# A shared expert's products split by token halves, the first ones issued inside the mixer's tail, and the first expert's weights rounded before the routing counts are ready

## The chip, the cores and the metric

One Trainium2 chip, one of its cores. A core has TensorE for products, VectorE and ScalarE for elementwise work, GpSimd (which here clears buffers and issues the indirect transfers) and SyncE (which issues the plain transfers). The metric is the time of one execution on the device in microseconds. Before the change it is 2189.88 us, the median of 3 runs (2187.87 to 2192.24).

## The reference

Two transformer blocks over 512 tokens of width 1024. The first block is a token mixer (a gated linear recurrence in both directions, a chunked spatial gate, two branches, an output product) followed by a mixture of experts; the second is attention and retention followed by a wide MLP. What matters here is the seam between the mixer of the first block and its mixture of experts:

```python
x_lat = x_lat + gt1 * rms_norm(y_lat, g_post_mix[l])
h2_lat = (rms_norm(x_lat, g_pre_ffn[l]) * (1.0 + sc2) + sh2).reshape(B * T, D)
scores = jax.nn.sigmoid((h @ w_router).astype(jnp.float32))   # then 4 of 8 groups, 8 of 64 experts
return acc[:N] + swiglu(h, w_sh_gu, w_sh_down)                # acc: the routed experts' weighted outputs
```

`swiglu(h, w_sh_gu, w_sh_down)` is the shared expert: `h @ w_sh_gu` is 512 tokens by 1024 times 1024 by 512 (256 gate columns and 256 up columns). It depends on `h` alone, not on the routing.

## The kernel before

The kernel is one program with five engine queues and orders written out by hand; each stage is a block that all engines leave together, and semaphores order the work inside a block. The mixer (`mixer`) and the mixture of experts (`moe`) are two such blocks, one behind the other.

**The mixer's tail on TensorE.** The output product `y` is made in 8 items `("y", c, tp)`: four column blocks `c`, two pairs `tp` of token tiles of 128. The items go round four PSUM banks; `("y",0,1)` is in bank 3, `("y",1,1)` in bank 0, `("y",2,1)` in bank 1, `("y",3,1)` in bank 2. VectorE and ScalarE normalize each tile into `h2` (lines 1096 to 1118). `turn_rows(t)` transposes the tile `t` of `h2` into banks 4 to 7 (line 1370), from which ScalarE (line 735) and VectorE (line 1124) copy it into `HT`, the transposed activations of 8 slices of 128 features by 512 tokens. Tiles 0 and 1 are turned between items of `y`; tiles 2 and 3 come behind `logits(0)` and `logits(1)`, the router's products of the first two tiles (line 1376). `logits(2)` ends the block for TensorE. `logits` of the last tile is the first thing TensorE does in the next block (line 2158). The router's products all go to bank 3.

**The start of the mixture of experts.** ScalarE takes the sigmoid of the logits (line 1739), VectorE picks groups and experts in a chain of small operations (lines 1912 to 1944, `mask_ready`) and goes on to routing weights and tables. TensorE then needs the mask for the ranks: running counts of tokens over tiles (lines 2178, 2180) and totals for each expert (line 2182), `ranks_done`. From these VectorE makes position tables and counts (lines 1964 to 1967, `tables_ready`, `cnt_ready`), then one-hot rows for each expert (line 1971). `find(0, o)` on TensorE (line 2190) multiplies the one-hots with token numbers and weights, VectorE makes indices of the product (lines 1980 to 1982), and GpSimd gathers the expert's token rows by an indirect transfer (line 1668). `turn(0, 0)` transposes the gathered rows (line 2199), ScalarE rounds them (line 1759) and VectorE takes the rest (line 2005), and `gate_up` starts the first expert (lines 2211 to 2215).

The shared expert's gate and up products are four units `shared_gate_up(m)` (line 2170): weights of 128 columns `m`, all 512 tokens, summed over 8 slices in bank `m`, in plain 32-bit floats. TensorE runs a product of this type as two instructions, so a unit is 16 instructions of 512 columns. Unit 0 stands ahead of the ranks, unit 1 behind them, unit 2 between `find(0,1)` and `find(0,2)`, unit 3 behind that. The weights of units 0 and 1 are `shared_first`, loaded in the mixer (line 466), those of units 2 and 3 come into the ring as the block's first large transfer (line 1607). `sh_full` counts finished units: ScalarE takes the SiLU of banks 0 and 1 (line 1744), VectorE multiplies with banks 2 and 3 (line 2066). SyncE issues the fourth gate-up load of the experts only at `sh_full` 4, since it overwrites the ring (line 1614), and GpSimd clears two buffers over `HT` then (line 1718).

**The first expert's weights.** Each expert's gate-up weights are rounded by ScalarE (`w_high`, line 1751) and the rest is taken by VectorE (`w_rest`, line 1997). For expert 0 ScalarE first waits for `cnt_ready` (line 1841), then does `w_high(0,0)`. VectorE does `shared_hidden(0)`, `w_rest(0,0)`, `shared_hidden(1)`, `x_rest(0,0)` in this order.

Of the kernel before, what the change touches and what calls it, by code (L numbers as in the profile page):

```python
# [25 lines left out]
P = 128  # L26
TOK, CTX, D = 512, 256, 1024
KD = D // P
# [176 lines left out]
def unit_ready(eng, s_unit, n):  # L205
    eng.wait_ge(s_unit[(n - U_MIX) % RING], 16)
# [7 lines left out]
def mixer(nc, sem, banks, mem, dram, s_unit, x, ctx_in, stream, rows, cols, const1, w_spatial, w_router):  # L214
# [7 lines left out]
    def grid(a, outer):  # L222
        return a.rearrange("p (a b) -> p a b", a=outer)
# [47 lines left out]
    HT = grid(mem["HT"][:, :], KD)  # L271
# [28 lines left out]
    def bank_free(pe, key):  # L300

        n = it.number[key]
        if n >= NBANK:
            _, by, count = it.order[n - NBANK]
            pe.wait_ge(freed_by[by], count)
# [4 lines left out]
    def item_read(key):  # L310

        _, by, count = it.order[it.number[key]]
        return freed_by[by], count
# [10 lines left out]
    s = {n: sem(n) for n in names}  # L324
# [5 lines left out]
    n = 0  # L330
# [26 lines left out]
    def turned_rows(t, q, width):  # L357

        b = grid(banks[4 + q][:, :], 2)
        return b[:, :, 256 - width:256] if t % 2 else b[:, :, 0:width]  # L360
# [17 lines left out]
    with nc.Block() as block:  # L378
# [777 lines left out]
        def _(pe):  # L1156
            mm = nc.tensor.matmul
# [36 lines left out]
            def full(key):  # L1194
                return bank_of(key)
# [4 lines left out]
            for n in range(U_ADAC):  # L1200
                pe.wait_ge(s_ada[ADA_SLOT[n] - 2], 16 * (1 + ADA_SLOT[:n].count(ADA_SLOT[n])))
                bank_free(pe, ("ada", n))
                w = grid(raw[ADA_SLOT[n]], KD)
                for k in range(KD):
                    last = mm(full(("ada", n))[0:2, 0:256], CSC[:, k, :], w[:, k, :], start=(k == 0), stop=(k == KD - 1))
# [4 lines left out]
            for c in range(16):  # L1210
                last = nc.tensor.transpose(full(("adaT",))[:, 2 * c:2 * c + 2], ADAR[0:2, P * c:P * (c + 1)],
                                           ident[0:2, 0:2])
# [103 lines left out]
            for r in range(8):  # L1316
# [3 lines left out]
                   stop=True).then_inc(s_full, 1)  # L1320
# [12 lines left out]
            for h in range(4):  # L1333
                bank_free(pe, ("aT", h))
                for t in range(NT):
                    last = nc.tensor.transpose(full(("aT", h))[:, t * P:(t + 1) * P], O[:, t, h * P:(h + 1) * P], ident)
# [28 lines left out]
            def turn_rows(t):  # L1365
                pe.wait_ge(s["h2_ready"], t + 1)
                for k in range(KD):
                    if t == 3 and k % 2 == 0:
                        pe.wait_ge(s["ht_act"], 3 + k // 2)
                    last = nc.tensor.transpose(turned_rows(t, k // 2, P)[:, k % 2, :], H2[:, t, k * P:(k + 1) * P], ident)  # L1370
                    if k % 2:
                        last.then_inc(s["ht_full"], 1)

            def logits(t):
                for k in range(KD):
                    mm(LOGITS[:, NE * t:NE * (t + 1)], HT[:, k, t * P:(t + 1) * P], WR[:, k, :], start=(k == 0),
                       stop=(k == KD - 1))
# [10 lines left out]
            pe.wait_ge(*item_read(("y", 0, 1)))  # L1388
            for t in range(2):
                logits(t)  # L1390
            turn_rows(2)
            turn_rows(3)
            logits(2)


def moe(nc, sem, banks, mem, dram, s_unit, s_feed, stream, experts, rows, hand, then):
# [10 lines left out]
    def grid(a, outer):  # L1407
        return a.rearrange("p (a b) -> p a b", a=outer)

    X = grid(mem["X"][:, :], NT)  # L1410
    HT = grid(mem["HT"][:, :], KD)
# [7 lines left out]
    at = [2 * GU + 2 * DN]  # L1419
# [75 lines left out]
    def unit(n):  # L1495
        return mem["shared_first"][:, :] if n == LOADU[0] else mem["ring"][:, (n - U_MIX) * UNIT:(n - U_MIX + 1) * UNIT]
# [8 lines left out]
    s = {n: sem("moe_" + n) for n in names}  # L1505
# [8 lines left out]
    def after(eng, name, i, o, c, k=1):  # L1514

        value = k * o + c + (4 * k) * i
        if not isinstance(value, int) or value > 0:
            eng.wait_ge(s[name], value)
# [57 lines left out]
    def woven_block(eng, i, u, done, first, later, ordinary):  # L1576

        count = eng.value_load(CNT[0:1, index(i, u)])
        with eng.If(count <= P):
            ordinary(i, u)  # L1580
        with eng.If(count > P):
            first(i, u, eng.snap(done[0]), eng.snap(done[1][u % 2]))
            counted(eng, i, u, done)
            with eng.If(count > 2 * P):
                with eng.Fori(2, 4) as b:
                    with eng.If(count > P * b):
                        later(i, u, eng.snap(done[0]), eng.snap(done[1][u % 2]))
                        counted(eng, i, u, done)
# [12 lines left out]
    with nc.Block() as block:  # L1601
# [133 lines left out]
        def _(act):  # L1735
# [10 lines left out]
            def w_high(i, o):  # L1746

                act.wait_ge(s_gu[o % 4], 16 * (o // 4 + 1) + 16 * i)
                after(act, "gu_begun", i, o, 0)
                for h in range(2):  # L1750
                    nc.scalar.activation(WH[o % 2][h], guslot[o % 4][:, HALF * h:HALF * (h + 1)], ACT.Copy).then_inc(  # L1751
                        s["w_high"], 1)

            def x_high(i, o):

                after(act, "t_done", i, o, 1)
                after(act, "gu_done", i, o - 2, 1)
                for h in range(2):
                    nc.scalar.activation(XGH[o % 2][:, 4 * h:4 * h + 4, :], grid(banks[h][:, :], 4), ACT.Copy).then_inc(
                        s["xg_high"], 1)  # L1760
# [72 lines left out]
            def body(i, u):  # L1833
# [4 lines left out]
                    x_high(i, u + 1)  # L1838
                woven_block(act, i, u, done, first_further, later_further, ordinary)

            act.wait_ge(s["cnt_ready"], 1)
            w_high(0, 0)
            x_high(0, 0)
            over_experts(act, body)
            last_out(LAST, 3, 0)
# [307 lines left out]
        def _(pe):  # L2153
            mm = nc.tensor.matmul
            done = counters(pe, "pe")

            for k in range(KD):
                last = mm(mem["logits"][:, NE * (NT - 1):NE * NT], HT[:, k, (NT - 1) * P:NT * P], WR[:, k, :],
                          start=(k == 0), stop=(k == KD - 1))
            last.then_inc(s["logits_done"], 1)  # L2160

            def shared_gate_up(m):

                n = LOADU[m // 2]
                unit_ready(pe, s_unit, n)
                if mem["logits"] is banks[m]:
                    pe.wait_ge(s["scores_ready"], 1)
                w = unit(n).rearrange("p (k c) -> p k c", k=KD)
                for k in range(KD):
                    last = mm(banks[m][:, :], w[:, k, (m % 2) * P:(m % 2 + 1) * P], HT[:, k, :],  # L2170
                              start=(k == 0), stop=(k == KD - 1))
                last.then_inc(s["sh_full"], 1)

            shared_gate_up(0)
            pe.wait_ge(s["mask_ready"], 1)
            for t in range(NT):
                o = banks[5][:, NE * t:NE * (t + 1)]
# [3 lines left out]
            for q in range(NT):  # L2181
                last = mm(banks[6][:, 0:NE], ONES, MSK[:, q, :], start=(q == 0), stop=(q == NT - 1))
            last.then_inc(s["ranks_done"], 1)

            def find(i, o):

                after(pe, "onehot", i, o, 1)
                after(pe, "idx_ready", i, o - 1, 1)
                for t in range(NT):
                    last = mm(banks[6][:, 0:4], ONEHOT[o % 2][:, t, :],  # L2190
                              R[:, t, index(i, o), :].rearrange("p a c -> p (a c)"),
                              start=(t == 0), stop=(t == NT - 1))
                last.then_inc(s["idx_done"], 1)
# [132 lines left out]
            def body(i, u):  # L2326
# [6 lines left out]
                    find(i, u + 3)  # L2333
                woven_block(pe, i, u, done, first_further, later_further, ordinary)

            shared_gate_up(1)
            pe.wait_ge(s["tables_ready"], 1)
            pe.wait_ge(s["cnt_ready"], 1)
            find(0, 0)
            find(0, 1)  # L2340
            shared_gate_up(2)
            find(0, 2)
            shared_gate_up(3)
            pe.wait_ge(s["sh_act"], 2)
            turn(0, 0)
            pe.wait_ge(s["sh_dve"], 2)
# [1120 lines left out]
```

## Time and profile before

| | us |
|---|---|
| median of 3 runs | 2189.88 (2187.87 to 2192.24) |
| profiled execution, span from first to last instruction | 2187.0 |
| TensorE busy in it | 2090.0 (96%) |
| VectorE, ScalarE, GpSimd busy | 1216.7, 962.7, 240.2 |

No time of its own is given for the profiled execution beside its span; the span is 2.9 us under the median of the runs, and inside their spread. The times of a row are microseconds from the start of the span. A matmul's own duration contains its latency, so neighbouring matmuls overlap: what one of them costs is read from the distance between starts. PEclk is the granted TensorE clock: 1.00 is 2.4 GHz, 0.50 is 1.2 GHz.

### The profile page before, as it was taken

What the parts mean: (1) busy time and instruction counts of PE and PEld (TensorE: products, weight loads), DVE (VectorE), ACT (ScalarE), POOL (GpSimd) and SP (SyncE); (2) the same over time, 40 slices, a digit from 0 to 9 for tenths busy, and PEclk for the clock granted to TensorE, in tenths of its full rate; (3) what the DMA queues carried; (4) which work ended last, traced back from release to release, by engine and by line L of the source; (5) the groups of instructions that cost most, each with busy time, mean ns of one, the idle gap of its engine ahead of it and who ended that gap; (6) DMA issues with size and microseconds to landing.
All of it is one profiled execution on the core that took longest, in us unless ns stands there. A gap on an engine that the chain in (4) does not pass through costs nothing.

```text
span 2187.0 us, 32763 instructions
## 1 busy us (share of the span) xinstructions
PE 2090.0 (96%) x12066; PEld 1683.1 (77%) x12067; DVE 1216.7 (56%) x2089; ACT 962.7 (44%) x1349; POOL 240.2 (11%) x217
## 2 busy tenths in 40 slices
PE   8999989998999899999999999999999999999998
PEld 4788977888567667666666766988888898899898
DVE  4859577455666556666556666356653244423433
ACT  4347375223366456666545664334332224312322
POOL 0004022000122132222213220000000000000000
PEclk9999999998999999999999999999999999999999
DMA  9921111264589678999978985311122213222221
GB/s 355 295 96 59 56 42 65 90 245 161 231 319 336 254 263 326 328 336 333 328 268 314 344 278 210 112 59 59 39 78 96 96 61 123 97 97 82 92 97 58
DMA packets 76666, 392.51 MB, mean 179 GB/s; under 512 B 16321, under 2 KB 32833, under 8 KB 46049
## 3 DMA queue, kind: packets, MB, share of 16 engines
q1 hardware_dynamic: 57506, 357.33, 43.7%
q0 software_dynamic: 19008, 33.22, 6.3%
q8 instruction: 87, 1.43, 0.3%
q14 instruction: 65, 0.53, 0.1%
HBM read 384.03 MB, written 42.48 MB: 195 GB/s over the span
## 4 chain that ended last, share of the span: by engine, by line
PE 55%; DMA 11%; DVE 4%; issue 3%; ACT 2%; POOLq 0%; DVEq 0%; SPq 0%; ACTq 0%; POOL 0%
PE bank L3294 16%; PE bank L2233 5%; DMA moe_work<-h_rows,moe_work 5%; DMA ffn_sums<-moe_work 5%; PE bank L2977 3%; PE bank L2979 3%; PE bank L2978 3%; PE bank L2211 3%; PE bank L2215 3%; PE bank L2214 3%; PE bank L2962 2%; PE bank L2964 2%; PE bank L2963 2%; PE bank L2199 2%; PE bank L2170 1%
## 5 line engine op out<-in xcount | busy, mean ns | idle before, releaser
L2579 DVE TENSOR_TENSOR b_w_rest<-ring,b_w_high 128x2048 fp32r<-128x2048 f32 x63 | 144.4, 2292 | 181.0 <-ACT b_w_high L2574 180.6
L2233 PE MATMUL bank<-moe_work 128*128 128x512 f32 x512 | 239.2, 608 | 0.3
L2211 PE MATMUL bank<-moe_gu_high,moe_x_high 128*128 128x512 f32 x512 | 206.9, 404 | 10.2 <-DVE moe_x_rest L2005 4.4
L1997 DVE TENSOR_TENSOR moe_gu_rest<-moe_work,moe_gu_high 128x2048 fp32r<-128x2048 f32 x64 | 143.8, 2289 | 126.9 <-ACT moe_gu_high L1751 126.9
L1997 DVE TENSOR_TENSOR moe_gu_rest<-ring,moe_gu_high 128x2048 fp32r<-128x2048 f32 x64 | 143.8, 2289 | 125.9 <-ACT moe_gu_high L1751 122.7
L2215 PE MATMUL bank<-moe_gu_high,moe_x_rest 128*128 128x512 f32 x512 | 201.5, 393 | 0.0
L2214 PE MATMUL bank<-moe_gu_rest,moe_x_high 128*128 128x512 f32 x512 | 200.9, 392 | 0.0
L2574 ACT ACTIVATE b_w_high<-ring 128x2048 fp32r<-128x2048 f32 x63 | 120.5, 1913 | 177.2 <-PE bank L3294 126.7
L2978 PE MATMUL bank<-b_w_rest,b_h_high 128*128 128x256 f32 x608 | 172.2, 283 | 0.0
L2233 PEld LDWEIGHTS bank<-moe_work 128*128 128x128 f32 x512 | 93.0, 192 | 92.2 <-issue 90.7
L1772 ACT ACTIVATE moe_work<-bank,moe_work 128x512 f32<-128x512 f32 x124 | 78.6, 685 | 187.3 <-PE bank L2233 119.7
L2977 PE MATMUL bank<-b_w_high,b_h_high 128*128 128x256 f32 x544 | 157.1, 289 | 2.2 <-DVE b_h_rest L2609 1.1
L2979 PE MATMUL bank<-b_w_high,b_h_rest 128*128 128x256 f32 x544 | 154.6, 284 | 0.0
L3294 PE MATMUL bank<-b_w_high,hidden_high 128*128 128x256 f32 x512 | 144.9, 283 | 0.0
L3294 PE MATMUL bank<-b_w_rest,hidden_high 128*128 128x256 f32 x512 | 144.6, 283 | 0.0
L3294 PE MATMUL bank<-b_w_high,hidden_rest 128*128 128x256 f32 x512 | 143.5, 280 | 0.0
L2211 PEld LDWEIGHTS bank<-moe_gu_high,moe_x_high 128*128 128x128 f32 x512 | 96.2, 188 | 33.6 <-issue 10.5
L1751 ACT ACTIVATE moe_gu_high<-ring 128x2048 fp32r<-128x2048 f32 x64 | 119.2, 1921 | 4.0 <-PE bank L2211 4.0
L1751 ACT ACTIVATE moe_gu_high<-moe_work 128x2048 fp32r<-128x2048 f32 x64 | 119.2, 1919 | 2.8 <-PE bank L2211 2.7
L1677 POOL DMA_INDIRECT ffn_sums<-moe_work x62 | 103.9, 1676 | 130.9 <-ACT moe_work L1772 77.8
L2978 PEld LDWEIGHTS bank<-b_w_rest,b_h_high 128*128 128x128 f32 x608 | 116.1, 191 | 0.2
L1668 POOL DMA_INDIRECT moe_work<-h_rows,moe_work x64 | 69.3, 1084 | 405.1 <-DVE moe_work L1982 394.4
(505 smaller groups left out, 4993.0 us busy)
## 6 DMA issues: line engine op xcount, KB each, us to landing
ring<-in_stream_dram SPq DMA_DIRECT2D x105, 1024.0 KB, 4.9
moe_work<-in_experts_dram SPq DMA_DIRECT2D x32, 2048.0 KB
moe_work<-in_experts_dram SPq DMA_DIRECT2D x64, 1024.0 KB
ring<-in_experts_dram SPq DMA_DIRECT2D x32, 2048.0 KB
X<-in_stream_dram SPq DMA_DIRECT2D x16, 512.0 KB, 8.1
mixer_work<-in_stream_dram SPq DMA_DIRECT2D x16, 512.0 KB, 6.6
X<-in_x_dram SPq DMA_DIRECT2D x8, 512.0 KB, 8.9
ffn_sums<-mixer_work SPq DMA_DIRECT2D x8, 512.0 KB, 4.9
```

The lines of the kernel that those rows point to most:

```text
L1751: nc.scalar.activation(WH[o % 2][h], guslot[o % 4][:, HALF * h:HALF * (h + 1)], ACT.Copy).then_inc(s["w_high"], 1)
L1997: v.tensor_tensor(WL[o % 4][h], guslot[o % 4][:, HALF * h:HALF * (h + 1)], WH[o % 2][h], ALU.subtract).then_inc(s["w_rest"], 1)
L2211: first = mm(banks[2][:, :], xh[:, k, :], wh[h][:, c], start=(k == 0), stop=False)
L2214: mm(banks[2][:, :], xh[:, k, :], wl[h][:, c], start=False, stop=False)
L2215: last = mm(banks[2][:, :], xl[:, k, :], wh[h][:, c], start=False, stop=(k == KD - 1))
L2233: product = mm(banks[bank + j][:, :], HDT[o % 2][:, k, :], w[:, k, 512 * j:512 * (j + 1)], start=(k == 0), stop=(k == 1))
L2574: nc.scalar.activation(high_at(u), raw(u), ACT.Copy).then_inc(s["w_high"], 1)
L2579: nc.vector.tensor_tensor(WL[u % FEED], raw(u), high_at(u), ALU.subtract).then_inc(s["w_rest"], 1)
L2977: mm(out, HH[:, k, at], high[:, k, :], start=(k == 0), stop=False)
L2978: mm(out, HH[:, k, at], rest[:, k, :], start=False, stop=False)
L2979: last = mm(out, HL[:, k, at], high[:, k, :], start=False, stop=(k == KD - 1))
L3294: ins = mm(bank, a, b, start=(first and i == 0), stop=(final and i == 2))
```

## The change

Three edits.

1. In the mixer's tail, between `logits(1)` and `turn_rows(2)`, TensorE computes the first two token tiles (256 of the 512 columns) of unit 0 and the first four of the eight slices of the same half of unit 1; the other four slices come between `turn_rows(3)` and `logits(2)`. Ahead of them stand waits for the weights `shared_first` and for the reading of the items in banks 0 and 1.
2. In the mixture of experts a unit is two halves of 256 columns, each of 16 instructions. Ahead of the ranks stand the second halves of units 0 and 1 and the first half of unit 2; behind the ranks the second half of unit 2; the two halves of unit 3 stand around `find(0,2)`. `sh_full` is raised at second halves alone.
3. ScalarE does `w_high(0,0)` ahead of its wait for `cnt_ready` instead of behind it.

```diff
             for t in range(2):
                 logits(t)
+            def shared_ahead(m, first, last):
+                w = grid(mem["shared_first"][:, :], KD)
+                for k in range(first, last):
+                    mm(banks[m][:, 0:2 * P], w[:, k, m * P:(m + 1) * P], HT[:, k, 0:2 * P], start=(k == 0),
+                       stop=(k == KD - 1))
+
+            pe.wait_ge(s_unit[0], 16)
+            pe.wait_ge(*item_read(("y", 1, 1)))
+            shared_ahead(0, 0, KD)
+            pe.wait_ge(*item_read(("y", 2, 1)))
+            shared_ahead(1, 0, KD // 2)
             turn_rows(2)
             turn_rows(3)
+            shared_ahead(1, KD // 2, KD)
             logits(2)
...
+            w_high(0, 0)
             act.wait_ge(s["cnt_ready"], 1)
-            w_high(0, 0)
             x_high(0, 0)
...
-            def shared_gate_up(m):
+            def shared_gate_up(m, half):
...
-                w = unit(n).rearrange("p (k c) -> p k c", k=KD)
+                w, at = unit(n).rearrange("p (k c) -> p k c", k=KD), slice(2 * P * half, 2 * P * (half + 1))
                 for k in range(KD):
-                    last = mm(banks[m][:, :], w[:, k, (m % 2) * P:(m % 2 + 1) * P], HT[:, k, :],
+                    last = mm(banks[m][:, at], w[:, k, (m % 2) * P:(m % 2 + 1) * P], HT[:, k, at],
                               start=(k == 0), stop=(k == KD - 1))
-                last.then_inc(s["sh_full"], 1)
+                if half:
+                    last.then_inc(s["sh_full"], 1)
 
-            shared_gate_up(0)
+            shared_gate_up(0, 1)
+            shared_gate_up(1, 1)
+            shared_gate_up(2, 0)
             pe.wait_ge(s["mask_ready"], 1)
...
-            shared_gate_up(1)
+            shared_gate_up(2, 1)
             pe.wait_ge(s["tables_ready"], 1)
             pe.wait_ge(s["cnt_ready"], 1)
             find(0, 0)
             find(0, 1)
-            shared_gate_up(2)
+            shared_gate_up(3, 0)
             find(0, 2)
-            shared_gate_up(3)
+            shared_gate_up(3, 1)
```

## Rows read from the trace of the kernel before

**Rows 1.** Busy time by stretch: seam and experts; columns: us, engines' busy us, PEclk, DMA.

```profile
538.40:579.20 40.80, 38.31 (x129) 21.37 (x129) 23.34 (x115) 9.03 (x10) 6.97 (x36) 0.92 0.63 251
579.20:1315.00 735.80, 708.51 (x3035) 494.80 (x3036) 457.41 (x903) 425.82 (x520) 178.76 (x130) 1.00 0.86 307
```

**Rows 2.** Timeline of TensorE, mixer's tail to the block's end; start, duration, operation, idle.

```profile
521.53 3.68 PE L1376 MATMUL bank<-const,HT 128*128 128x64 f32 x32
529.43 1.97 PE L1370 MATMUL bank<-const,h 128*128 128x128 f32 x8 [4.22 <-DVE h L1118]
532.27 1.97 PE L1370 MATMUL bank<-const,h 128*128 128x128 f32 x8 [0.87 <-DVE h L1118]
534.03 2.76 PE L1376 MATMUL bank<-const,HT 128*128 128x64 f32 x16
538.77 3.21 PE L2158 MATMUL bank<-const,HT 128*128 128x64 f32 x16 [1.98 <-PEq L192]
```

**Rows 3.** The same timeline, start of the experts' block.

```profile
541.77 9.23 PE L2170 MATMUL bank<-HT,shared_first 128*128 128x512 f32 x16
550.84 0.55 PE L2178 MATMUL bank<-moe_work,const 128*128 128x64 f32 x4
...
553.91 7.08 PE L2170 MATMUL bank<-HT,shared_first 128*128 128x512 f32 x16
...
562.25 7.11 PE L2170 MATMUL bank<-HT,ring 128*128 128x512 f32 x16
...
569.56 7.11 PE L2170 MATMUL bank<-HT,ring 128*128 128x512 f32 x16
576.51 1.04 PE L2199 MATMUL bank<-const,moe_work 128*128 128x128 f32 x8
579.20 0.48 PE L2211 MATMUL bank<-moe_gu_high,moe_x_high 128*128 128x512 f32 x1 [1.65 <-DVE moe_x_rest L2005]
```

**Rows 4.** Busy time and granted clock of two stretches.

```profile
529.40:531.40 2.00, 1.97 (x8) 1.57 (x8) 1.90 (x4) 1.36 (x4) 0.00 (x0) 0.50 0.59 244
...
546.10:576.50 30.40, 29.92 (x100) 15.71 (x99) 18.19 (x69) 4.79 (x4) 2.29 (x2) 1.00 0.61 251
```

**Rows 5.** Timeline of TensorE in the second block: plain 32-bit products of 256 columns.

```profile
1451.93 3.97 PE L3009 MATMUL bank<-b_qaT_kaT 64*128 64x256 f32 x16
...
1538.02 1.89 PE L3068 MATMUL bank<-b_VR,b_scratch 128*128 128x256 f32 x8
1539.75 1.03 PE L3079 MATMUL bank<-b_VR,b_KR 128*128 128x256 f32 x4
```

**Rows 6.** Timeline of TensorE: tiles 0 and 1 turned at full clock.

```profile
514.13 1.91 PE L1370 MATMUL bank<-const,h 128*128 128x128 f32 x16
```

**Rows 7.** Timeline of VectorE: last tile of h2, mask, tables, first index, first weights' rest.

```profile
530.93 1.28 DVE L1118 SCALAR_TENSOR_TENSOR h<-h,sums,adarow 128x1024 f32<-128x1024 f32 x1
...
549.67 0.43 DVE L1944 TENSOR_TENSOR moe_work<-moe_work 128x256 f32<-128x256 f32 x1
...
555.49 0.42 DVE L1964 SCALAR_TENSOR_TENSOR moe_work<-bank,moe_work 128x256 f32<-128x256 f32 x1
...
561.51 0.15 DVE L1982 TENSOR_TENSOR moe_work<-bank,moe_work 128x1 int32<-128x1 f32 x1
...
570.19 4.50 DVE L1997 TENSOR_TENSOR moe_gu_rest<-moe_work,moe_gu_high 128x2048 fp32r<-128x2048 f32 x2
```

**Rows 8.** Timeline of ScalarE and GpSimd: first weights rounded, first gather's issue.

```profile
561.52 3.70 ACT L1751 ACTIVATE moe_gu_high<-moe_work 128x2048 fp32r<-128x2048 f32 x2
...
562.73 1.28 POOL L1668 DMA_INDIRECT moe_work<-h_rows,moe_work  x1 [20.92 <-DVE moe_work L1982]
```

**Rows 9.** Busy time by stretch: the DMA engines behind the first two gathers.

```profile
566.00:568.00 2.00, 2.00 (x6) 0.85 (x5) 0.00 (x0) 0.00 (x0) 0.00 (x0) 1.00 0.37 109
568.00:570.00 2.00, 2.00 (x9) 1.12 (x8) 0.53 (x1) 0.00 (x0) 0.00 (x0) 1.00 0.00 0
```

**Rows 10.** The chain that ended last, experts' stage: its longest gather; start, us.

```profile
1074.70 19.29 DMA moe_work<-h_rows,moe_work
```

## The prediction, made before the changed kernel ran

> **What bounds the kernel now.** I read four views in this order: busy time by stretch, the timeline of TensorE over the seam between mixer and experts, that of VectorE and GpSimd there, and the chain that ended last. The first says that TensorE works in 38.3 of the 40.8 us between the blocks' border and the first expert's product, and in 708.5 of 735.8 us of the experts [rows 1]: what is taken from TensorE in the seam should count, if nothing else is late next. The timeline shows two other things. In the mixer's tail TensorE stands idle for 4.22 us ahead of `turn_rows(2)` and 0.87 us ahead of `turn_rows(3)`, each time for a tile of `h2` from VectorE [rows 2]; and behind the first idle time it runs at the lower clock [rows 4]. In the experts' block it goes from unit to unit: unit 0 from 541.77, ranks from 550.84, unit 1 from 553.91, two finds, unit 2 from 562.25, a find, unit 3 from 569.56, the turn at 576.51, the first expert at 579.20 [rows 3]. There the waits are small: the mask is there at 550.1 (549.67 + 0.43) [rows 7], just when unit 0 ends.
>
> **Prices.** At full clock unit 2 or 3 with a find or the turn behind it takes 562.25 to 569.56 or 569.56 to 576.51; the second is 6.95, of which 6.9 is the unit (16 instructions of 512 columns) [rows 3]. Half a unit has 16 instructions of 256 columns. The nearest row is L3068, plain 32-bit and 128 by 256: 8 starts from 1538.02 to 1539.75, 0.216 us each [rows 5]. The dear end is L3009, (3.97 - 0.38) / 15 = 0.24, with 64 rows and waits of its own inside [rows 5]; the cheap end is half of 0.43, 0.215. I take 0.216, the same shape: 16 of them are 3.46 us, half a unit costs half of a unit, and the weights, loaded twice as often, stay hidden. A transpose at full clock is (1.91 - 0.27) / 15 = 0.11 us [rows 6], a router instruction (3.68 - 0.28) / 31 = 0.11 us [rows 2].
>
> **Edit 1, the mixer's tail.** `logits(1)` is issued out at 525.1 (521.53 + 32 x 0.11). The three waits put in should be over by then: the two items were finished ahead of the last item of `y`, which itself is done at 521.5, and the weights are issued before any item of the last token pair. If one were late, everything on TensorE to the block's end would stand behind it, but only what outlasts the 4.22 us of idle time would count. 24 instructions take 5.2 us, to 530.3. This is 0.9 later than `turn_rows(2)` began (529.43), but at full clock its 8 transposes take 0.9 and not the 1.97 of [rows 2], so it ends at 531.2, as before (531.4). `turn_rows(3)` cannot start before its tile: 530.93 + 1.28 = 532.2 [rows 7]. Then come 8 transposes (0.9, to 533.1), 8 products (1.7, to 534.9) and `logits(2)` (16 x 0.11 = 1.8, to 536.7). Before, the block's last product ended at 534.03 + 2.76 = 536.8 [rows 2]. So 6.9 us of products are put into the tail and the end stands still: 5.1 us of idle time and 2.8 us that the lower clock cost pay for them. The sum of this edit on the border is -0.1, bounds: -0.1, and with 0.24 an instruction +0.7. If the tile of `h2` came earlier this cover would be gone and all 6.9 would lie on the path; VectorE is busy from 523.8 to 532.2 without a stop, so it won't.
>
> **Edit 2, the experts' block.** Of 4 units 3 are left, as 6 halves: 4 x 6.9 - 6 x 3.46 = -6.8 us, if TensorE stays the bound to the turn. The order inside: ahead of the ranks are now three halves, one more than before. Ranks start at 550.84 + 3.46 = 554.3 and end 3.07 later (550.84 to 553.91) at 557.4. VectorE came to the tables at 555.49 with the ranks long there [rows 7]; now it waits 1.9 us and has counts at 557.4 + 1.1 = 558.5 (before 556.5). First one-hot 559.4. TensorE does the second half of unit 2 meanwhile; from a unit's start to the next with two finds between is 8.34 before (553.91 to 562.25), now 8.34 - 6.9 + 3.46 = 4.9, to 562.3, the very time it was. So the ranks' delay is hidden by the half unit, with 1.4 us to spare. Half of unit 3 and a find: 7.31 - 3.44 = 3.9, to 566.2; the other half, to 569.7; the turn there instead of at 576.51: -6.8.
>
> Who is late next? Four candidates. The gather's rows: index at about 561.8 as before (561.51 + 0.15), issue at 562.7 [rows 8], and the DMA engines have moved both gathers by 568.0 [rows 9]; they are needed at 569.7, 1.7 us to spare. VectorE: its first `shared_hidden` can follow at 563.5, since `sh_full` 3 is there at 560.8, and `w_rest(0,0)` takes 4.5 [rows 7], to 568.8, ahead of `shared_hidden(1)` at 569.8. Weights of units 2 and 3 are wanted 3 us earlier than by the old order; issued at 538.8, they were never seen to be late, but their landing under load is the thinnest cover, and 1 us is what it might cost. SyncE's fourth load and GpSimd's clearing hang on `sh_full` 4 and move up with it, onto DMA engines that stand at 0 from 568 [rows 9].
>
> **Edit 3.** `w_high(0,0)` moves from behind the counts to behind the SiLU of bank 1, about 551 to 555 (3.70 us [rows 8]). Its reader `w_rest(0,0)` starts at 563.5 at the earliest; left in place it would end at 558.5 + 3.7 = 562.2, also in time. Worth 0; it would cost something only if it slowed VectorE's small operations between 551 and 555.5, and there are 1.9 us in hand. Behind it on ScalarE waits only `x_high(0,0)`, which is due at 570.
>
> **Sum.** -6.8 - 0.1 = -6.9 us at 579.20. What follows is triggered by TensorE's progress (loads by begun or done experts), so the whole chain moves with it. Span 2187.0 - 6.9 = 2180.1; against the median, 2189.88 - 6.9 = 2183.0.
>
> **Rivals.**
> 1. *The clock falls in the tail all the same.* TensorE still has a gap of 1.0 us between the two turns, with transposes on both sides. For it: after the 4.22 us gap the rows stand at 0.50 through both turns [rows 4], and transposes did not bring it back. Against it: at 514 eight plus eight transposes stood among products without a fall [rows 6], and 5.2 us of dense products now lie ahead. Price: behind the gap lie 4.4 us of work at full clock; wholly at half they cost 3.5 more (`logits(2)` was half slow already: 2.76), I take half of it, 1.7. Then -5.2, 2184.7.
> The Trainium skill (TensorE: Matmul & The Clock Gate, Part 4: PE-mode transpose) says that transposes do not count as activity for the clock as products do; by that rule the stretch from 530.3 to 533.1 is quiet and the time is the rival's 2184.7, otherwise 2183.0.
> 2. *The experts' stage takes part of it back.* It is near another bound: DMA engines at 0.86 [rows 1], single gathers of 19.3 us on the chain [rows 10]. If such a transfer rather than TensorE's start sets a stretch, up to half of the gain, 3.4 us, is lost: 2186.5, or the stage shuffles by as much either way. Against it: no load is issued by a clock, each hangs on an expert's progress.
> 3. *Slower: the gather becomes the wait of the seam.* The mechanism is edit 2's delay of the ranks: if find(0,0), its index and the gather come late or the gather lands under load, TensorE stands at `turn(0,0)`. In the experts a gather takes up to 19.3 us [rows 10]; issued at 562.9 it would land at 582, 5.6 later than the turn was: 2189.88 + 5.6 = 2195.5. It decides against the change from a landing at 576.5 on. Against it: the loads issued at the block's start were through by 564 and the rows show the engines at 0.37 and then 0 [rows 9].
> 4. *The change saves nothing there*: the new halves run at 0.24. Then +2.4 in the seam, +0.7 in the tail, -3.8 in all: 2186.1.
>
> **How the numbers follow.** Forecast 0.58, rival 1 0.14, rival 2 0.13, rival 3 0.05, rival 4 0.04; the remaining 0.06 is for the experts' stage coming out slower than before by its own scatter. A measurement of this kernel can tell 0.2%, 4.4 us, from no change. Faster by that: the forecast, rival 1 and a third of the others that end near 2185.5, 0.76. Within it: 0.16. Slower: 0.08. The likeliest time is 2183.0; the runs of before spread over 4.4 us, so its own range is 2181 to 2185, and with rivals 1, 2 and 4 it is 2180.0 to 2187.0.
>
> **What would show it.** In the changed profile: 24 products of 256 columns from 525.1 at PEclk 1.00, `turn_rows(3)` at 532.2, the block's end near 536.8; ranks at 554.3; the turn at 569.7 without a wait for the gather; the first expert at 572.3. If the granted clock is 0.50 in 532 to 536, rival 1 holds; if the wait ahead of L2199 names the gather, rival 3; if the first expert is at 572.3 and the last one's end has not moved by 6.9, rival 2. The prediction is wrong if the products don't start ahead of 529, or if the border moves by more than 1 us.

## The result

The changed kernel took 2184.87 us (median of 16 runs, 2180.03 to 2192.71) beside 2191.26 us for the kernel before in the same measurement; the ratio is 0.9978, 95% interval 0.9968 to 0.9987, that is 4.8 us less (2.8 to 7.0). The two medians lie further apart, 6.4 us; the ratio goes by all the runs and not by the medians, and it is what this text goes by where it gives a difference with an interval. It was measured twice more, beside the experiments: 0.9971 (0.9956 to 0.9986) and 0.9980 (0.9966 to 0.9994). The three ratios give about -5.2 us (the differences of the three pairs of medians -5.5) where -6.9 was forecast. Single runs of one kernel lie up to 17 us apart, so the small terms below are read from profiles and not from times.

The profiled execution has a span of 2179.2 us. The lines of the changed kernel are numbered a little higher: L1396 is `shared_ahead`, L2172 the router's last product, L2184 `shared_gate_up`, L2195 to L2199 the ranks, L2207 the finds, L2216 the turn and L2228 the first product of an expert. First its tail of the mixer on the timeline of TensorE (start, duration, operation, idle before it and what ended it), which answers to [rows 2]:

```profile
526.27 3.68 PE L1376 MATMUL bank<-const,HT 128*128 128x64 f32 x32
529.79 5.40 PE L1396 MATMUL bank<-HT,shared_first 128*128 128x256 f32 x24
535.02 1.04 PE L1370 MATMUL bank<-const,h 128*128 128x128 f32 x8
537.02 1.09 PE L1370 MATMUL bank<-const,h 128*128 128x128 f32 x8 [0.95 <-DVE h L1118]
537.95 1.89 PE L1396 MATMUL bank<-HT,shared_first 128*128 128x256 f32 x8
539.67 1.89 PE L1376 MATMUL bank<-const,HT 128*128 128x64 f32 x16
543.52 2.60 PE L2172 MATMUL bank<-const,HT 128*128 128x64 f32 x16 [1.95 <-PEq L192]
```

Everything is 4.7 us later than in the first profile, on code that is the same in both up to the first line; that is scatter of the stages ahead. Counted from there, the tail is 543.52 - 526.27 = 17.25 us, and it was 538.77 - 521.53 = 17.24. The products (line 1396) fill the 4.22 us of waiting, the 0.95 us ahead of tile 3 is left, the two turnings take 1.04 and 1.09 us instead of 1.97, and the last router products 1.89 instead of 2.76. The granted clock says why, by stretches as in [rows 4] (us, engines' busy us, PEclk, DMA):

```profile
529.80:535.00 5.20, 5.20 (x26) 4.56 (x26) 4.99 (x8) 2.71 (x6) 0.00 (x0) 1.00 0.01 6
537.90:543.00 5.10, 3.67 (x26) 3.32 (x24) 0.66 (x2) 0.38 (x1) 0.00 (x0) 1.00 0.23 93
545.00:548.00 3.00, 3.00 (x11) 2.64 (x11) 0.64 (x4) 1.67 (x2) 1.59 (x19) 0.50 0.72 256
548.50:572.80 24.30, 23.83 (x131) 21.44 (x130) 20.38 (x101) 4.91 (x4) 4.27 (x2) 1.00 0.87 358
```

It is at 2.4 GHz through the whole tail, where it was at 1.2 GHz from the end of the first idle time to the middle of the last router products. Then the start of the experts' block, answering to [rows 3]:

```profile
545.91 8.21 PE L2184 MATMUL bank<-HT,shared_first 128*128 128x256 f32 x32
553.96 3.62 PE L2184 MATMUL bank<-HT,ring 128*128 128x256 f32 x16
557.41 0.55 PE L2195 MATMUL bank<-moe_work,const 128*128 128x64 f32 x4
...
560.48 3.67 PE L2184 MATMUL bank<-HT,ring 128*128 128x256 f32 x16
563.80 0.69 PE L2207 MATMUL bank<-selected,onehot 128*128 128x4 f32 x4
564.97 0.58 PE L2207 MATMUL bank<-selected,onehot 128*128 128x4 f32 x4 [0.47 <-DVE moe_work L1996]
565.40 3.70 PE L2184 MATMUL bank<-HT,ring 128*128 128x256 f32 x16
568.75 0.69 PE L2207 MATMUL bank<-selected,onehot 128*128 128x4 f32 x4
569.30 3.70 PE L2184 MATMUL bank<-HT,ring 128*128 128x256 f32 x16
572.84 1.04 PE L2216 MATMUL bank<-const,moe_work 128*128 128x128 f32 x8
575.60 0.51 PE L2228 MATMUL bank<-moe_gu_high,moe_x_high 128*128 128x512 f32 x1 [1.72 <-DVE moe_x_rest L2019]
```

From the border (the start of the router's last product, 543.52) to the turn of the first expert's rows it is 29.3 us, and it was 576.51 - 538.77 = 37.7. There is no wait in it but the 0.47 us for the first index, as before (0.48). The ranks stand at border + 13.9 instead of + 12.1, and what follows does not feel it. Part of the 8.4 us is the clock and not the work: behind the border it was at 1.2 GHz for 3.4 us here and for 6.8 in the first profile of before (see the next section and e12). The other engines, in pieces of their own timelines, answering to [rows 7, 8]:

```profile
554.46 0.42 DVE L1958 TENSOR_TENSOR moe_work<-moe_work 128x256 f32<-128x256 f32 x1
560.76 0.43 DVE L1978 SCALAR_TENSOR_TENSOR moe_work<-bank,moe_work 128x256 f32<-128x256 f32 x1 [0.48 <-PE bank L2199]
567.28 4.50 DVE L2011 TENSOR_TENSOR moe_gu_rest<-moe_work,moe_gu_high 128x2048 fp32r<-128x2048 f32 x2
```

```profile
556.32 3.71 ACT L1765 ACTIVATE moe_gu_high<-moe_work 128x2048 fp32r<-128x2048 f32 x2 [1.57 <-DMA moe_work<-in_experts_dram]
```

```profile
565.88 1.28 POOL L1682 DMA_INDIRECT moe_work<-h_rows,moe_work  x1 [19.30 <-DVE moe_work L1996]
567.47 2.99 POOL L1682 DMA_INDIRECT moe_work<-h_rows,moe_work  x1 [0.31 <-issue]
```

VectorE now waits 0.48 us for the ranks (2.08 in e12, where the spell at 1.2 GHz is the long one; 1.9 was forecast), the first weights are rounded 7.2 us earlier than VectorE wants them, and the first gather is issued at border + 22.4 (before + 24.0), 7 us ahead of the turn.

The experts' stage in one row, against the second of [rows 1]:

```profile
575.60:1309.70 734.10, 706.54 (x3042) 496.16 (x3043) 457.20 (x903) 425.01 (x520) 178.37 (x130) 1.00 0.87 308
```

### The profile page after: what moved, and what is told of

The parts are those of the page before. It is cut to its first block, busy times and chain, and to the rows that moved or that the text cites. A ratio compares the mean times of both kernels' runs of the same rounds, so it can differ in the third digit from the quotient of the medians.

```text
span 2179.2 us, 32893 instructions
## 1 busy us (share of the span) xinstructions
PE 2083.3 (96%) x12130; PEld 1692.7 (78%) x12131; DVE 1216.8 (56%) x2089; ACT 961.3 (44%) x1349; POOL 241.9 (11%) x217
## 4 chain that ended last, share of the span: by engine, by line
PE 56%; DMA 10%; DVE 4%; issue 3%; ACT 2%; POOLq 0%; DVEq 0%; SPq 0%; ACTq 0%; POOL 0%
PE bank L3311 16%; DMA ffn_sums<-moe_work 8%; PE bank L2250 6%; PE bank L2994 3%; PE bank L2228 3%; PE bank L2996 3%; PE bank L2995 3%; PE bank L2232 3%; PE bank L2231 3%; PE bank L2979 2%; PE bank L2980 2%; PE bank L2981 2%; PE bank L2216 1%; DVE moe_gu_rest L2011 1%; PE bank L2184 1%
## 5 line engine op out<-in xcount | busy, mean ns | idle before, releaser
L2228 PE MATMUL bank<-moe_gu_high,moe_x_high 128*128 128x512 f32 x512 | 207.5, 405 | 12.8 <-issue 6.1
L2228 PEld LDWEIGHTS bank<-moe_gu_high,moe_x_high 128*128 128x128 f32 x512 | 96.6, 189 | 34.8 <-issue 11.3
```

Of the source, the lines that this page charges most:

```text
L2228: first = mm(banks[2][:, :], xh[:, k, :], wh[h][:, c], start=(k == 0), stop=False)
```

## The stages over all profiles

Each profile was cut at five points on TensorE's timeline: the first router product of the mixer's tail, the border, the turn, the first product of the first expert, and the last product of that kind (L2211 before, L2228 after) of the last expert. "Behind" is the rest of the span. The last column says from when to when, counted from the border, the granted clock was 1.2 GHz; a start ahead of the border means that it had not come back since the idle time of the tail.

| kernel | tail | border to turn | first to last expert | behind | at 1.2 GHz, from the border |
|---|---|---|---|---|---|
| before | 17.2 | 37.7 | 737.4 | 870.4 | +0.5 to +7.3 |
| before again (e11) | 18.0 | 37.6 | 735.3 | 872.5 | -10.6 to +6.5 |
| changed | 17.2 | 29.3 | 733.9 | 869.7 | +1.2 to +4.6 |
| changed (e1) | 17.3 | 29.3 | 741.6 | 868.9 | +1.1 to +4.5 |
| changed (e12) | 17.3 | 31.0 | 731.4 | 869.4 | +0.4 to +7.2 |
| e2, six slices | 16.4 | 29.3 | 735.7 | 871.5 | +1.9 to +5.3 |
| e3, four halves more | 17.2 | 44.8 | 736.0 | 871.7 | +0.5 to +7.3 |
| e4, halves in place | 18.0 | 38.1 | 735.2 | 869.3 | -13.3 to +7.2 |
| e5, four halves ahead | 17.3 | 36.3 | 736.9 | 869.1 | +0.4 to +7.2, +24.3 to +31.1 |
| e6, two halves ahead | 17.2 | 31.0 | 740.9 | 871.4 | +0.9 to +7.7 |
| e7, first weights back | 17.2 | 31.0 | 735.0 | 869.3 | +0.3 to +7.2 |
| e8, no products in the tail | 18.0 | 30.8 | 738.7 | 869.1 | -10.6 to +6.4 |
| e9, six slices, four behind the turn | 16.4 | 28.6 | 744.3 | 870.4 | +1.9 to +5.3 |
| e10, sixteen halves more | 17.2 | 86.2 | 746.0 | 871.1 | +0.3 to +7.2 |

The unaltered changed kernel has both lengths of the spell, 3.4 us in two of its profiles and 6.8 in the third. In all the profiles with products in the tail the spell is the short one where the clock fell 1.1 us or more behind the border, and the long one where it fell 0.9 us or less behind it.

## The experiments

Theory: TensorE bounds the seam, so what leaves it there is gained; what is put into the tail is paid for by idle time and by the clock; the later stages pass a shift on. The main rival: the experts' stage, near the limit of its transfers, takes part of it back.

**e1 and e12: the changed kernel unaltered, twice.**

> The changed kernel unaltered, beside the three others of this call. My theory: of the seam's 9.2 us less between border and turn in the first profile (37.7 before, 29.3 after), 6.8 us are the two half units that left, the rest (1.6 to 1.7) is that the clock stood at 1.2 GHz for 3.4 us instead of 6.8 us behind the border, which is chance; so this profile shows a border-to-turn time of 29.3 or of 31.0 us, the tail (first router product to border) 17.2 again, and the time against the kernel before is -4.5 to -7 us. Rival (the experts' stage takes part back): seam shorter by 6.8 or more again, but the stage from the first expert's first product to the last one's is longer than 737.4 us by 2 us or more.

> The changed kernel unaltered, beside e9 and e10. Theory: -5 to -7 us against the kernel before, tail 17.2, border to turn 29.3 or 31.0.

2186.93 us (12 runs) and 2185.51 us (12 runs), 6.4 and 4.4 us under the kernel before by their ratios, the second a little less than expected. The tail is 17.3 both times, border to turn 29.3 and 31.0. (The difference of the first two profiles is 8.4 us; the 9.2 in the text of e1 is a slip.) The split holds: with 6.8 us at 1.2 GHz on either side it is 37.74 (576.51 - 538.77) against 30.98 (571.84 - 540.86), 6.8 us for the two halves that left; 1.7 us more go with the shorter spell. The rows of e12, on TensorE's timeline:

```profile
540.86 3.28 PE L2172 MATMUL bank<-const,HT 128*128 128x64 f32 x16 [1.98 <-PEq L192]
...
571.84 1.04 PE L2216 MATMUL bank<-const,moe_work 128*128 128x128 f32 x8
```

The stage of the experts was 741.6 in e1 and 731.4 in e12, so one profile of either kernel says nothing on the rival.

**e4: halves at the old places.**

```diff
-            shared_gate_up(0)
+            shared_gate_up(0, 0)
+            shared_gate_up(0, 1)
...
```

> The kernel before with each shared unit made as two halves of 256 columns at the unit's old place, nothing moved. Theory: 16 instructions of 256 columns cost 3.46 us, half of 6.9, so the border to turn time stays at 37.7 us (or 36.0 with the shorter spell at 1.2 GHz) and the time is that of the kernel before. Rival (the doubled weight loads cost): at 0.24 us an instruction it is 3.1 us more, 40.8 us.

2193.17 us, ratio 1.0003 (0.9988 to 1.0018). On TensorE's timeline, units 2 and 3 as halves:

```profile
569.83 7.15 PE L2170 MATMUL bank<-HT,ring 128*128 128x256 f32 x32
576.63 0.69 PE L2192 MATMUL bank<-selected,onehot 128*128 128x4 f32 x4
577.18 7.15 PE L2170 MATMUL bank<-HT,ring 128*128 128x256 f32 x32
584.17 1.04 PE L2201 MATMUL bank<-const,moe_work 128*128 128x128 f32 x8
```

577.18 to 584.17 is 6.99 us for 32 instructions of 256 columns, and 6.95 for 16 of 512 in [rows 3]. The split costs nothing and 0.24 us an instruction is refuted. Border to turn is 38.1, with the clock down until border + 7.2. A version with the halves at their old places is no faster than the kernel before, so it is the moving that gains.

**e8: the tail without its products.** The first halves of units 0 and 1 are left out of the computation.

```diff
             pe.wait_ge(s_unit[0], 16)
             pe.wait_ge(*item_read(("y", 1, 1)))
-            shared_ahead(0, 0, KD)
             pe.wait_ge(*item_read(("y", 2, 1)))
-            shared_ahead(1, 0, KD // 2)
...
-            shared_ahead(1, KD // 2, KD)
```

> The changed kernel with the products ahead of and behind the turning of tiles 2 and 3 left out of the mixer's tail (its waits stay), so the first token halves of units 0 and 1 are not computed. Theory: these 6.9 us of products cost nothing where they stand; first router product to border stays 17.2 us, the idle time of 4.2 and 0.9 us is back and with it a spell at 1.2 GHz ahead of the border; everything behind the border is as in the changed kernel. Rival (they cost part of their time): the tail is shorter than 17.0 us and the whole as much faster.

2188.46 us, ratio 0.9988 (0.9971 to 1.0005). The tail on TensorE's timeline and its clock:

```profile
531.54 1.94 PE L1370 MATMUL bank<-const,h 128*128 128x128 f32 x8 [4.30 <-DVE h L1118]
534.29 1.97 PE L1370 MATMUL bank<-const,h 128*128 128x128 f32 x8 [0.81 <-DVE h L1118]
536.05 3.51 PE L1376 MATMUL bank<-const,HT 128*128 128x64 f32 x16
541.52 3.64 PE L2169 MATMUL bank<-const,HT 128*128 128x64 f32 x16 [1.96 <-PEq L192]
```

```profile
530.70:541.50 10.80, 7.21 (x32) 6.67 (x33) 4.29 (x8) 3.13 (x10) 0.00 (x0) 0.51 0.23 97
541.50:547.00 5.50, 5.48 (x21) 5.14 (x22) 1.40 (x14) 2.89 (x4) 2.84 (x32) 0.50 0.70 244
```

With 6.9 us less to do the tail is not shorter but longer, 18.0 us: the clock goes down in the idle time and does not come back until 6.4 us behind the border. The same is seen in the kernel before in e11 and in e4; only the first profile of before had it back at 535.8. So the products in the tail are free, and in three of four profiles without them TensorE was 0.7 us worse off.

**e2: two slices more ahead of tile 2.**

```diff
-            shared_ahead(1, 0, KD // 2)
+            shared_ahead(1, 0, 6)
...
-            shared_ahead(1, KD // 2, KD)
+            shared_ahead(1, 6, KD)
```

> Six instead of four slices of unit 1's first half stand ahead of the turning of tile 2, two instead of four behind that of tile 3. Theory: the tail is bounded by TensorE from router product to border but for the 0.95 us of waiting for tile 3 of h2; two slices more (4 x 0.216 = 0.86 us) fill it, so the tail is 16.4 instead of 17.2 us, tile 3 is turned at once when it comes, and the kernel is 0.9 us faster than the changed one, too little for the times. Rival (VectorE's and ScalarE's copies of tile 2, later by 0.86 us, hold back the turning of tile 3): the wait moves behind the first transposes of tile 3 and the tail stays at 17.2.

2183.08 us, ratio 0.9959 (0.9940 to 0.9979). On TensorE's timeline:

```profile
528.73 6.26 PE L1396 MATMUL bank<-HT,shared_first 128*128 128x256 f32 x28
534.83 2.22 PE L1370 MATMUL bank<-const,h 128*128 128x128 f32 x16
536.89 1.03 PE L1396 MATMUL bank<-HT,shared_first 128*128 128x256 f32 x4
```

The 16 transposes of both tiles stand in one group, with hardly a gap (2.22 us, of which 1.9 is work); the tail is 16.4, 0.9 less, as expected. The rival (the copies hold tile 3 back) is refuted.

**e5 and e6: four or two halves ahead of the ranks.**

```diff
             shared_gate_up(2, 0)
+            shared_gate_up(2, 1)
             pe.wait_ge(s["mask_ready"], 1)
...
-            shared_gate_up(2, 1)
             pe.wait_ge(s["tables_ready"], 1)
```

In e6 the other way round, `shared_gate_up(2, 0)` too stands behind the ranks:

```diff
-            shared_gate_up(2, 0)
             pe.wait_ge(s["mask_ready"], 1)
...
+            shared_gate_up(2, 0)
             shared_gate_up(2, 1)
```

> The changed kernel with both halves of unit 2 ahead of the ranks (four halves instead of three), none directly behind them. Theory: ranks come 3.46 us later still, and behind them TensorE has nothing until VectorE has made counts, tables and the first one-hot (about 2 us after the ranks) and then waits for the first index; of the 3.46 us only 1.4 were to spare, so border to turn grows by 1.5 to 2.5 us over the changed kernel's 29.3 (31.0 with a longer spell at 1.2 GHz). Rival (the gather lands late as well): the wait ahead of the turn names the gather and the growth is over 3 us.

> The changed kernel with two halves ahead of the ranks and both halves of unit 2 behind them. Theory: the order of the halves around the ranks costs nothing as long as a half stands behind them, the sum on TensorE is the same, so border to turn stays 29.3 us (31.0). Rival (mask_ready becomes the wait): the ranks would start at border + 9 or so, before the mask is there at border + 11.3, TensorE idles up to 2 us, and border to turn grows by as much; that would be the reason for three halves ahead.

e5: 2192.26 us, ratio 1.0009 (0.9994 to 1.0024), the whole gain gone. Border to turn is 36.3, 5.3 us over e12 with the same spell behind the border, more than twice what was expected. Its timeline and clock:

```profile
563.21 0.98 PE L2208 MATMUL bank<-selected,onehot 128*128 128x4 f32 x4 [2.18 <-DVE onehot L1985]
...
565.51 5.87 PE L2184 MATMUL bank<-HT,ring 128*128 128x256 f32 x16
```

```profile
562.00:563.00 1.00, 0.00 (x0) 0.00 (x0) 0.96 (x6) 0.00 (x0) 0.00 (x0) 1.00 0.84 360
...
566.00:567.00 1.00, 1.00 (x4) 0.74 (x3) 1.00 (x5) 0.00 (x0) 0.81 (x1) 0.50 0.00 0
```

2.18 us of idle time for the one-hot is what was foreseen. At the end of it the clock falls to 1.2 GHz once more, from 563.1 to 569.9, and the half unit takes 5.87 us instead of 3.70. The wait gives some 2.1 of the 5.3 us, the clock the rest. Neither the gather nor the mask was the wait. e6: 2187.64 us, ratio 0.9988 (0.9970 to 1.0006), border to turn 31.0, as e12: two halves ahead are as good as three while the spell at 1.2 GHz is the long one, since then the ranks stand at border + 12.1 anyway. Whether the mask would be late with the short spell was not seen. So the order around the ranks has a free place and an edge: one half more costs 5.3 us.

**e7: the first weights rounded behind the counts again.**

```diff
-            w_high(0, 0)
             act.wait_ge(s["cnt_ready"], 1)
+            w_high(0, 0)
```

> The changed kernel with w_high(0,0) behind the wait for the counts again. Theory: worth nothing; ScalarE rounds from about counts to counts + 3.7 us, VectorE's w_rest(0,0) starts at border + 23.8 in both, border to turn and border to first expert stay as in the changed kernel (29.3 and 32.1). Rival (it matters): w_rest(0,0) starts later and the first expert's product comes more than 2.8 us behind the turn.

2187.67 us, ratio 0.9983 (0.9966 to 1.0001). ScalarE's timeline has it at border + 19.9:

```profile
559.61 3.71 ACT L1765 ACTIVATE moe_gu_high<-moe_work 128x2048 fp32r<-128x2048 f32 x2 [7.06 <-DVE moe_work L1981]
```

It ends at 563.3 and `w_rest(0,0)` starts at 565.1. Border to turn 31.0 and turn to first expert 2.8 are those of e12. Edit 3 is worth nothing.

**e3 and e10: a delay put in.** The product of half a unit made 4 and 16 more times into bank 3 ahead of the real one.

```diff
             find(0, 2)
+            for _ in range(4):              # e10: 16
+                shared_again()              # 16 instructions of 256 columns
             shared_gate_up(3, 1)
```

> The changed kernel with the product of half a unit made four more times (into bank 3, overwritten again by the real one) ahead of the last half unit, nothing else: 64 instructions of 256 columns, 13.8 us more on TensorE ahead of the first expert. Theory (what the seam loses or gains is passed on whole by the experts' stage): border to turn 29.3 + 13.8 = 43.1 us (or 44.8), the stage of the experts unchanged at 734 to 738 us, the time 13.8 us over the changed kernel's, so about +8 us against the kernel before. Rival (the experts' stage is held by transfers and gives back part of a shift): the stage is shorter by several us than in the changed kernel, and the time is only 5 to 9 us over the changed kernel's.

> The changed kernel with the product of half a unit made sixteen more times ahead of the last half unit: 256 instructions of 256 columns, 55.3 us. Theory (the later stages pass a shift on whole): the time is 55.3 us over the changed kernel's run beside it, within 2 us. Rival (the experts' stage gives back a share): e3 gave 11.5 of 13.8 us; at that share it is 46 us over.

e3: 2198.17 us, ratio 1.0027 (1.0012 to 1.0041); border to turn 44.8, that is 31.0 + 13.8. e10: 2241.21 us, ratio 1.0222 (1.0202 to 1.0243); border to turn 86.2. Against the changed kernel (median of all 40 runs 2185.5) they are 12.7 and 55.7 us over, for 13.8 and 55.3 put in; by the ratios, each against the changed kernel measured beside it, 12.3 and 53.0, some 5 us either way in e10 with its 5 runs. A share of the kind that would turn 6.9 into 5.2 us, three quarters, would leave 42 of the 55.3. So a shift is passed on whole, and the rival as it was put, a stage set by transfers rather than by TensorE's start, is refuted. A loss of one or two us that does not grow with the shift is not excluded by it.

**e11: the kernel before, a second profile.**

> The kernel before, for a second profile. Theory: first router product to border 17.2 to 17.9 us, border to turn 37.7 (36.0 with the short spell at 1.2 GHz), first to last expert's first product within 734 to 742 us, the scatter that the changed kernel and its variants show. Rival (the change lengthens the experts' stage): it is at 736 us or below again, as in the first profile and in e4, while the changed kernel's variants average 737.8.

2190.3 us, ratio 0.9993 (0.9977 to 1.0009). Tail 18.0, border to turn 37.6, experts 735.3. With e4 the unmoved order has 737.4, 735.3 and 735.2 in the experts' stage; the 11 profiles of the changed kernel and its variants average 738.2, from 731.4 to 746.0. The difference of 2.2 us is about what three values against a scatter of 4.5 leave open, and it comes from the variants: the three profiles of the changed kernel as it is (733.9, 741.6, 731.4) average 735.6, the three with the old order 736.0. Nor do the profiles show a loss from the first router product to the end of the span: 1652.9, 1659.9 and 1651.8 us for the changed kernel, 1665.4, 1666.1 and 1663.2 (e4) for the old order.

**e9: a version for use.** e2, and the last four slices of unit 3 behind `turn(0,0)`, in the wait for the rounded rows.

```diff
-            shared_gate_up(3, 1)
+            shared_gate_up(3, 1, 0, KD // 2)
             pe.wait_ge(s["sh_act"], 2)
             turn(0, 0)
-            pe.wait_ge(s["sh_dve"], 2)
+            shared_gate_up(3, 1, KD // 2, KD)
+            pe.wait_ge(s["sh_dve"], 1)
...
             w_rest(0, 0)
-            shared_hidden(1)
             x_rest(0, 0)
+            shared_hidden(1)
```

> The version with six slices ahead of tile 2, and the last four slices of unit 3's second half moved behind turn(0,0), into the 1.7 us in which TensorE waits for the rounded rows; VectorE takes x_rest(0,0) ahead of shared_hidden(1). Theory: border to first expert falls from 32.1 to 30.5 us (33.8 to 32.2 with the longer spell at 1.2 GHz), the tail is 16.4, and the kernel is 2.5 us faster than the changed one. Rival (the gather is now late): turn(0,0), due 1.7 us earlier at border + 27.6 (29.3), waits for the rows of the gather, and border to first expert stays at about 32.

2180.61 us (12 runs), ratio 0.9958 (0.9942 to 0.9974), beside 0.9980 for the changed kernel measured with it. On TensorE's timeline:

```profile
568.35 1.97 PE L2184 MATMUL bank<-HT,ring 128*128 128x256 f32 x8
571.12 1.06 PE L2216 MATMUL bank<-const,moe_work 128*128 128x128 f32 x8 [0.80 <-DMA moe_work<-h_rows,moe_work]
572.02 1.89 PE L2184 MATMUL bank<-HT,ring 128*128 128x256 f32 x8
```

Both came about: border to first expert is 573.66 - 542.55 = 31.1 us (32.1 in the changed kernel, 30.5 expected), since half of the 1.7 us is now a wait of 0.80 for the gather. The gather was issued at border + 22.4 as in the changed kernel, but it landed at + 28.4 and not at + 27.7. In both, the last of the large loads issued at the block's start, some 18 us ahead of the gather, had landed 0.15 us earlier, at + 28.3 and + 27.5; and in e12, where the gather was issued 1.7 us later (+ 24.0), it landed at + 27.7 all the same. In these profiles the gather's landing goes with that load's and not with its own issue, so an earlier index alone would probably gain nothing; no run tried it. The median of e9 is the lowest of all; its interval and the changed kernel's still overlap, and 0.9 us of the tail and 1.0 of the seam are what the profiles show.

## Why the prediction was right, and where not

- *The price of a half unit*, 3.46 us: 3.5 in e4 and e3. Right.
- *Edit 1*, the border moved by -0.1 (bounds to +0.7): 17.2 against 17.2 in the first pair of profiles, and counted from the first router product every event of the tail is within 0.1 us of its forecast. What pays for the 6.9 us is put too high there: not 5.1 us of idle time but 4.1, as 0.95 ahead of tile 3 stay idle (e2 fills them), and 2.8 from the clock. Mis-sized in one term: the kernel before was taken from its one profile, in which the clock came back within the last router products, at 535.8. In e11 and e4 it did not, and then edit 1 is worth -0.7 us.
- *Rival 1* (the clock falls in the tail all the same): none of the ten profiles with the products in the tail shows it; in the changed kernel the granted clock is 1.00 from 535.0 to 537.9, through both turnings and the 0.95 us between. The measured -5.2 us is the number that this rival had, by coincidence: its mechanism did not happen. The rule that transposes do not count as activity (the Trainium skill, TensorE: Matmul & The Clock Gate, Part 4: PE-mode transpose) gave the rival's time as the prediction applied it, and that did not come; the rule itself is not contradicted, since products surround the transposes. In e8, where transposes and router products alone stand between idle times, the clock stays at 0.51 for 10.8 us.
- *Edit 2*, -6.8 us to the turn: 37.7 to 31.0 with the same clock behind the border. Right. In four of the ten profiles with products in the tail the spell at 1.2 GHz there was 3.4 us and the turn 1.7 us earlier still; that was not forecast. The changed kernel unaltered shows both, so the edit does not fix it; whether the denser tail makes the short spell more frequent is open, as the old order was seen in three profiles only.
- *The delay of the ranks is hidden.* Right, and its spare time of 1.4 us had the right size for the wait (e5: 2.18 us, 3.46 - 1.4 = 2.1). What its loss costs was not: the clock more than doubles it. *The gather has time in hand* (1.7 us): right in size, 1.6 us (landed at border + 27.7, the turn at + 29.3), but not quite for the reason given. The prediction has the block's first loads through by 564, border + 25.2; in e11, the same kernel, the last of them lands at + 26.7, and in the changed kernel the gather lands right behind it (see e9). *Rival 3* did not happen.
- *The weights' landing as thinnest cover*: the weights of units 2 and 3 were there at border + 7.0, 3.4 us ahead of their first use. The expert's own landed later, 12.8 us behind the border; ScalarE waited 1.57 us for them, on which nothing hung.
- *Edit 3*, 0: right (e7).
- *The sum*, -6.9: the direction and the range held, and the seam gives it, 6.8 us at the same clock and more where the clock is kinder. The absolute 2184.87 us is 1.9 over the forecast 2183.0, and 1.4 of that is its starting point: the kernel before came out at 2191.26 and not at 2189.88, a median of three runs. Of the whole, -5.2 us is measured. The interval of the first measurement reaches to -7.0; the three taken together, an estimate from their intervals, leave 1.5 us either way, so that -6.9 is just outside. Where the missing 1.7 us would be is open. The step that could hold it is "the whole chain moves with it": e3 and e10 show that a delay passes the later stages whole within their noise, and the experts' stage of the changed kernel as it is averages 735.6 us beside 736.0 for the old order, with profiles of one kernel 10 us apart. Neither shows a loss there, and neither can exclude one of this size.

## What to carry to other kernels

Work that depends on early tiles alone is free when it is put into an engine's wait for late ones, up to the wait's length, and where the wait would drop the clock it may be put in a little beyond: here 5.2 us of products (6.0 in e2) fit a gap of 4.2, as the work behind them then ran at 2.4 GHz. A wait of 2 us on TensorE cost 5 in e5, as the clock fell at its end, so price a lost cover with the clock. To learn whether a small gain survives the later stages, put in a delay many times as large (here eight times) and see whether it arrives whole; what it can't show is a small loss that stays the same whatever the shift.

## What was not expected of the hardware

The clock that fell in the wait of 4.2 to 4.3 us stayed at 1.2 GHz for 17 us in e8 and e11 and for 20.5 us in e4, through 16 transposes and 32 router instructions of 64 columns, and rose only behind the border, with the shared products running; in the first profile of before it had risen for 3.4 us in between. At the end of a wait of only 2.2 us, with the ranks of 64 columns ahead of it and the finds of 4 columns behind (e5), it fell as well. The first expert's 2 MB of weights landed 12.3 us after their issue with four other large loads issued behind it, while the 1 MB ahead of them took 7.0.
